# Waiting for four gathered V rows at once instead of row by row in the expert sums of a decoder-trunk kernel

## The chip, the cores and the metric

The kernel runs on one core of one Trainium2 chip. The metric is the device time of one execution in microseconds (us). The kernel before took 2316.21 us, the median of 3 runs (2313.36 to 2319.8).

## The reference

A trunk of two layers runs over 256 prompt tokens and 32 sample tokens (8 sequences of 4), width 1024, float32. Layer 0 mixes tokens with a short gated convolution, layer 1 with RWKV-7; each is followed by a PEER expert channel mixer, and that is where the change lies. Cut to it:

```python
q = (hc @ wq).reshape(-1, PEER_HEADS, D_QUERY)           # 8 heads
s1, s2 = q_first_half . k1, q_second_half . k2           # 128 scores each
v1, i1 = lax.top_k(s1, 16); v2, i2 = lax.top_k(s2, 16)
sc, ci = lax.top_k(v1[..., None] + v2, 16)               # 16 experts a head
eidx = i1[ci // 16] * 128 + i2[ci % 16]
z = gelu(einsum('cd,chkd->chk', hc, u_tab[eidx]))        # U rows, 1024 wide
coef = softmax(sc) * z
out = einsum('chk,chkd->cd', coef, v_tab[eidx])          # V rows: the "V sums"
```

Every token picks 8 x 16 experts, each a row of 1024 floats (4 KB) from a U table and one from a V table in HBM.

## The kernel before, in words

An expert layer is cut into 18 units (`UNITS`). A unit has 128 pairs of (token, head), one to a partition, and 16 experts for each (`TOPK`). So it needs 16 gathers from the U table and 16 from the V table; one gather (`gather`, L1854) is an indirect DMA on GpSimd that brings 128 rows of 4 KB, one per partition, 512 KB. In this document such a gather's tile is called a row of the V ring or of the U ring. Over both layers there are 576 U gathers and 576 V gathers. Both rings, U and V, have 8 slots (`RING`).

GpSimd issues the gathers alternately, V row k of a unit and then U row k of the next unit (`experts`, from L1863). Before a U gather it waits until VectorE is done with the slot (L1867); before a V gather until TensorE has freed it (L1874, semaphore `v_free`). In the last unit of a layer only V gathers are left.

VectorE multiplies every landed U row with the tokens' hidden states and sums (L1434), and between these it runs the top-k selection of later units. From the sums come the coefficients, which TensorE regroups (`regroup_coefs`, L592) and VectorE spreads into `ST` (L1426).

TensorE makes the V sums (`v_sums`, L644 to L654): for V row k it multiplies the weights `ST[:, k, :]` (128 x 32) with the gathered row, in two halves of 512 columns (i = 0, 1), into two PSUM banks. The 16 rows of a unit go in 4 batches of 4 (`BATCH`). The order is i = 0 for rows 0 to 3, then i = 1 for rows 0 to 3. The last of the 8 adds 4 to `v_free`, and with that GpSimd may fill those four slots again: V row 0 of batch b waits for the end of batch b - 2.

There is no scheduler. Each engine runs its program as written, and TensorE's program in a unit is: coefficients regrouped, batches 0 and 1, indices of the next unit regrouped (`regroup_indices`, L582), batches 2 and 3. The semaphore `v_landed` of a slot says that its gather has landed.

Of the kernel before, what the change touches and what calls it, by code (L numbers as in the profile page):

```python
# [28 lines left out]
RING = 8  # L29
BATCH = 4  # L30
# [123 lines left out]
def build(nc, a, out):  # L154
    with ExitStack() as ctx:
# [3 lines left out]
        def sem(name):  # L159
            return ctx.enter_context(nc.semaphore(name))  # L160
# [173 lines left out]
        v_land = [sem(f"v_landed{i}") for i in range(RING)]  # L334
# [102 lines left out]
        def v_slot(k):  # L437

            return (k + BATCH) % RING
# [49 lines left out]
        def _(pe):  # L489
# [106 lines left out]
            def experts(layer):  # L596
# [46 lines left out]

                def v_sums(lu, q):  # L644
                    u = u0 + lu
                    for i in range(2):
                        for j in range(BATCH):
                            k = BATCH * q + j
                            if i == 0:
                                pe.wait_ge(v_land[v_slot(k)], u * 32 + 16 * (k // RING + 1))  # L650
                            m = pe.matmul(ps[QUAD * j:QUAD * (j + 1), ACC_BANK + i, :], ST[:, k, :],  # L651
                                          RVV[:, v_slot(k), i * 512:(i + 1) * 512], start=(lu % 8 == 0 and q == 0),
                                          stop=(lu in TILE_ENDS and q == 3), skip_group_check=True)
                    m.then_inc(v_free, BATCH)  # L654

                v_begin(0)
                v_sums(0, 0)
                v_sums(0, 1)
                pe.wait_ge(s_q, 16 * (layer + 1))

# [22 lines left out]
                for lu in range(UNITS):  # L683
                    u = u0 + lu
                    if lu in (7, 15):
                        rows_of_h((lu + 1) // 8)
                    if lu > 0:
                        v_begin(lu)
                        v_sums(lu, 0)
                        v_sums(lu, 1)  # L690
                    if lu + 1 < UNITS:
                        regroup_indices(u + 1)
                    v_sums(lu, 2)
                    v_sums(lu, 3)
# [1263 lines left out]
```

## Time and profile before

| | before |
|---|---|
| median of 3 runs | 2316.21 us |
| profiled execution, span from first to last instruction | 2319.7 us |
| TensorE matmuls busy | 1617.8 us (70%) |
| VectorE busy | 1325.5 us (57%) |
| GpSimd busy | 1104.7 us (48%) |
| ScalarE busy | 297.2 us (13%) |
| HBM read | 712.99 MB |

The profile gives the span of its execution; no separate time of the whole call stands beside it. The span lies 3.5 us above the median of the runs and at the upper end of their range. Busy shares are averages over the stages. The V sums run in two stretches, one for each layer, about 292 to 1030 us and 1572 to 2298 us. "Clock" is the clock that TensorE was granted: 1.00 stands for 2.4 GHz and 0.50 for 1.2 GHz. The tensor `ARENA` holds the two rings and much else, so a V gather reads `ARENA<-in_peer_v,CURV`, and a matmul of the V sums `ps<-ARENA,ST`.

### The profile page before, as it was taken

To read this page: it belongs to the slowest core of one execution; us is meant where nothing else is said; L and a number is where in the kernel's file an instruction comes from. 1 tells how busy PE (TensorE), PEld (TensorE's weight loads), DVE (VectorE), ACT (ScalarE), POOL (GpSimd) and SP (SyncE) were. 2 spreads that over 40 slices of the span, in tenths; PEclk is the share of its full clock that TensorE was granted. 3 is DMA by queue.
4 is the path that set the end of the run, shared out by engine and by line. 5 is a ranking of instruction groups with operands and counts; after the bars stand their busy time and mean duration, and the time that the engine had idled before them with its cause. 6 is when DMAs were issued, how large, how long until landed. Compare 5 with 4: busy or idle time off the path is not lost.

```text
span 2319.7 us, 25971 instructions
## 1 busy us (share of the span) xinstructions
PE 1617.8 (70%) x9952; PEld 738.9 (32%) x9952; DVE 1325.5 (57%) x3282; ACT 297.2 (13%) x605; POOL 1104.7 (48%) x1218
## 2 busy tenths in 40 slices
PE   6998956665655655578967997895555666555666
PEld 3666721010100101026745996573111011010112
DVE  1032677667666666433166456557766666666643
ACT  3111110100101000011133221112010010100001
POOL 2000557777777777630000000045777777777772
PEclk9999977768777677799988997897777767778768
DMA  9664699999999999963331003459999999999995
GB/s 404 239 243 174 245 388 404 404 409 409 409 409 409 406 400 410 411 245 146 118 145 38 3 3 119 163 212 345 391 409 409 409 409 408 404 408 409 393 409 220
DMA packets 176379, 718.64 MB, mean 310 GB/s; under 512 B 19712, under 2 KB 20224, under 8 KB 169344
## 3 DMA queue, kind: packets, MB, share of 16 engines
q0 software_dynamic: 165888, 604.05, 66.0%
q1 hardware_dynamic: 8208, 106.78, 11.7%
q10 hardware_dynamic: 2160, 6.14, 0.7%
q8 instruction: 79, 1.29, 0.2%
q14 instruction: 44, 0.36, 0.0%
HBM read 712.99 MB, written 3.91 MB: 309 GB/s over the span
## 4 chain that ended last, share of the span: by engine, by line
DMA 33%; PE 32%; POOL 15%; DVE 11%; issue 7%; ACT 1%; DVEq 0%; POOLq 0%; SPq 0%; ACTq 0%
DMA ARENA<-in_peer_u,CURU 18%; PE ps L557 16%; POOL ARENA L1854 15%; DMA ARENA<-in_peer_v,CURV 13%; PE ps L651 4%; DVE ARENA L1434 3%; PE ps L807 3%; PE ps L836 1%; PE ps L516 1%; PE ps L526 1%; DMA W<-in_w_ada 1%; PE ps L844 1%; DVE ARENA L1577 1%; PE ps L542 1%; PE ps L731 1%
## 5 line engine op out<-in xcount | busy, mean ns | idle before, releaser
L651 PE MATMUL ps<-ARENA,ST 128*32 128x512 f32 x2304 | 847.7, 899 | 501.1 <-DMA ARENA<-in_peer_v,CURV 412.1
L1434 DVE SCALAR_TENSOR_TENSOR ARENA<-ARENA,ps 128x1024 f32<-128x1024 f32 x576 | 700.7, 1220 | 423.6 <-DMA ARENA<-in_peer_u,CURU 413.9
L1854 POOL DMA_INDIRECT ARENA<-in_peer_u,CURU x576 | 544.3, 945 | 578.2 <-DVE GX L1385 401.3
L1854 POOL DMA_INDIRECT ARENA<-in_peer_v,CURV x576 | 540.3, 938 | 255.1 <-issue 151.0
L651 PEld LDWEIGHTS ps<-ARENA,ST 128*32 128x32 f32 x2304 | 130.7, 135 | 1137.4 <-DMA ARENA<-in_peer_v,CURV 871.6
L557 PE MATMUL ps<-H,W 128*128 128x288 f32 x1024 | 261.4, 418 | 2.8 <-DVEq L1745 2.8
L557 PEld LDWEIGHTS ps<-H,W 128*128 128x128 f32 x1024 | 199.2, 196 | 61.5 <-issue 3.2
L1894 POOL MEMSET W<- 128x4128 f32 x1 | 3.5, 3537 | 348.7 <-PE ps L807 348.7
L1054 ACT ACTIVATE GX<-GX 128x16 f32<-128x16 f32 x36 | 7.8, 215 | 1090.2 <-DVE GX L1385 1090.1
L557 PE MATMUL ps<-ARENA,W 128*128 128x288 f32 x512 | 127.3, 412 | 0.0
L557 PEld LDWEIGHTS ps<-ARENA,W 128*128 128x128 f32 x512 | 98.8, 193 | 27.6
L807 PE MATMUL ps<-W 64*64 64x64 f32 (+1 forms) x2112 | 68.4, 223 | 10.3 <-DVEq L1225 9.8
L526 PE MATMUL ps<-W,CT 128*32 128x512 f32 x384 | 53.8, 695 | 31.2 <-DVEq L1225 13.4
L807 PEld LDWEIGHTS ps<-W 64*64 64x64 f32 (+1 forms) x2112 | 66.9, 139 | 11.7 <-DVEq L1225 11.1
L1243 DVE SCALAR_TENSOR_TENSOR GA<-ADA,PAR 128x72 f32<-128x72 f32 x4 | 0.9, 234 | 120.1 <-ACTq L1032 87.6
L1279 DVE SCALAR_TENSOR_TENSOR X<-ps,ADA,X 128x256 f32<-128x256 f32 x32 | 15.5, 483 | 93.6 <-PE ps L701 50.6
L1520 DVE SCALAR_TENSOR_TENSOR ARENA<-ARENA,PAR,H 128x288 f32<-128x288 f32 x48 | 21.8, 515 | 81.3 <-PE ps L557 80.3
L592 PE MATMUL ps<-ARENA,CONS 128*32 128x16 f32 x288 | 10.1, 204 | 81.4 <-DVE ARENA L1422 81.4
L973 ACT ACTIVATE ARENA<-ps 128x288 f32<-128x288 f32 (+3 forms) x76 | 38.2, 516 | 133.3 <-PE ps L557 85.6
L1434 DVE DVE_READ_ACCUMULATOR ARENA<-ARENA,ps 128x1 f32 x576 | 47.5, 82 | 0.0
L592 PEld LDWEIGHTS ps<-ARENA,CONS 128*32 128x32 f32 x288 | 6.4, 119 | 126.7 <-DVE ARENA L1422 125.8
L516 PE MATMUL ps<-sel,scr 128*128 128x9 f32 x120 | 21.4, 306 | 36.4 <-ACT scr L973 36.4
(250 smaller groups left out, 1474.0 us busy)
## 6 DMA issues: line engine op xcount, KB each, us to landing
W<-in_w_ada SPq DMA_DIRECT2D x24, 2048.0 KB, 11.2
W<-in_peer_wq SPq DMA_DIRECT2D x8, 2048.0 KB, 8.2
W<-in_conv_w_in SPq DMA_DIRECT2D x6, 2048.0 KB, 14.3
ARENA<-in_peer_u,CURU POOLq DMA_INDIRECT x576, 8.9
ARENA<-in_peer_v,CURV POOLq DMA_INDIRECT x576, 8.9
W<-in_conv_w_out SPq DMA_DIRECT2D x2, 2048.0 KB, 9.9
W<-in_rwkv_wr SPq DMA_DIRECT2D x2, 2048.0 KB, 14.7
W<-in_rwkv_wk SPq DMA_DIRECT2D x2, 2048.0 KB, 10.0
```

The lines of the kernel that those rows point to most:

```text
L516: m = pe.matmul(o[:, m4 * NCOND:(m4 + 1) * NCOND], ADR[j % 2][:, m4 * P:(m4 + 1) * P], sel[:, 0:NCOND], start=True, stop=True)
L526: m = pe.matmul(o[QUAD * g:QUAD * (g + 1), :], CT[:, k, 0:QUAD], W[:, t % WRING, k, :], start=(k < 4), stop=(k >= 4))
L542: m = pe.matmul(o[:, 0:TOK], ones[:], SQ[:, c, :], start=(c == 0), stop=(c == DC - 1))
L557: m = pe.matmul(o[:, 0:TOK], W[:, t % WRING, k, (m0 % 4) * P:(m0 % 4 + 1) * P], rhs[:, k, :], start=(k == 0), stop=(k == DC - 1))
L651: m = pe.matmul(ps[QUAD * j:QUAD * (j + 1), ACC_BANK + i, :], ST[:, k, :], RVV[:, v_slot(k), i * 512:(i + 1) * 512], start=(lu % 8 == 0 an ...
L731: done(pe.matmul(o[:, 0:TOK], L2[0:n, i, c * P:(c + 1) * P], LM[0:n, i, :], start=True, stop=True))
L807: m = pe.matmul(o[r, j * nb:(j + 1) * nb], left[r, j, :], right[r, j, :], start=True, stop=True)
L836: m = pe.matmul(o[rows, h % 8 * HS:h % 8 * HS + HS], left(h), right(h), start=first and h == 8 * q, stop=False, skip_group_check=True)
L844: m = pe.matmul(o[rows, j * P:(j + 1) * P], f[:, c, now], state_of(2 * tile + ch, c), start=False, stop=True, skip_group_check=True)
L973: act.activation(dst, src(o), func, **kw).then_inc(free, 1)
L1434: v.scalar_tensor_tensor(RU[:, k % RING, :], RU[:, k % RING, :], 1.0, HROW, ALU.mult, ALU.mult, accum_out=ZB[:, u % 2, k:k + 1]).then_inc( ...
L1854: pool.indirect_dma_start(ring[:, slot, :], None, tab, bass.IndirectOffsetOnAxis(ap=idx, axis=0)).then_inc(landed[slot], 16)
```

## The change

Before, each row's landing was waited for just in front of that row's first matmul. Now TensorE waits for all four landings of the batch and then runs the 8 matmuls. Matmuls, their order, the slots, the point at which they are freed and all other engines' programs stay as they are.

```diff
                 def v_sums(lu, q):
                     u = u0 + lu
+                    for k in range(BATCH * q, BATCH * q + BATCH):
+                        pe.wait_ge(v_land[v_slot(k)], u * 32 + 16 * (k // RING + 1))
                     for i in range(2):
                         for j in range(BATCH):
                             k = BATCH * q + j
-                            if i == 0:
-                                pe.wait_ge(v_land[v_slot(k)], u * 32 + 16 * (k // RING + 1))
                             m = pe.matmul(ps[QUAD * j:QUAD * (j + 1), ACC_BANK + i, :], ST[:, k, :],
```

TensorE's program, before, from the coefficients of a unit through its batches 0 and 1 to the indices of the next one (`v_landed4` is the semaphore of slot 4, and so on; `coefs_placed` says that `ST` is written):

```order
L592 MATMUL ps<-ARENA,CONS 32x16 x3
L651 MATMUL ps<-ARENA,ST 32x512 [waits v_landed4,coefs_placed]
L651 MATMUL ps<-ARENA,ST 32x512 [waits v_landed5]
L651 MATMUL ps<-ARENA,ST 32x512 [waits v_landed6]
L651 MATMUL ps<-ARENA,ST 32x512 [waits v_landed7]
L651 MATMUL ps<-ARENA,ST 32x512 x4
L651 MATMUL ps<-ARENA,ST 32x512 [waits v_landed0]
L651 MATMUL ps<-ARENA,ST 32x512 [waits v_landed1]
L651 MATMUL ps<-ARENA,ST 32x512 [waits v_landed2]
L651 MATMUL ps<-ARENA,ST 32x512 [waits v_landed3]
L651 MATMUL ps<-ARENA,ST 32x512 x4
L582 MATMUL ps<-ARENA,CONS 32x16 [waits coefs_placed,v_indices_ready,indices_spread]
```

The same place in the changed kernel:

```order
L592 MATMUL ps<-ARENA,CONS 32x16 x3
L651 MATMUL ps<-ARENA,ST 32x512 [waits v_landed6,v_landed5,v_landed7,v_landed4,coefs_placed]
L651 MATMUL ps<-ARENA,ST 32x512 x7
L651 MATMUL ps<-ARENA,ST 32x512 [waits v_landed2,v_landed3,v_landed1,v_landed0]
L651 MATMUL ps<-ARENA,ST 32x512 x7
L582 MATMUL ps<-ARENA,CONS 32x16 [waits coefs_placed,v_indices_ready,indices_spread]
```

No matmul has moved; the waits of rows 1 to 3 have come forward to row 0's matmul, so rows 0 to 2 can no longer start before row 3 is there.

## Rows read from the trace of the kernel before

**Rows 1.** Cores: span and mean granted clock.

```profile
core 0: 2319.7 us, clock 0.812
```

**Rows 2.** The page: clock, DMA share and GB/s in 40 slices.

```profile
PEclk9999977768777677799988997897777767778768
DMA  9664699999999999963331003459999999999995
GB/s 404 239 243 174 245 388 404 404 409 409 409 409 409 406 400 410 411 245 146 118 145 38 3 3 119 163 212 345 391 409 409 409 409 408 404 408 409 393 409 220
```

**Rows 3.** Waits: engine line waited for, us in total, times, longest us.

```profile
PEld ps L651 <- DMA ARENA<-in_peer_v,CURV: 871.6, 443, 12.2
...
POOL ARENA L1854 <- PE ps L651: 103.6, 81, 10.2
```

**Rows 4.** L1854, the gathers: time from issue to landing.

```profile
DMA to landing us min/median/max: 4.3/8.9/19.0
```

**Rows 5.** Windows over both stretches, L651 alone: PE, PEld, clock, DMA share, GB/s.

```profile
292.00:1030.00 738.00, 423.56 (x1152) 65.67 (x1152) 0.75 1.01 401
1572.00:2298.00 726.00, 423.65 (x1152) 65.00 (x1152) 0.75 1.01 396
```

**Rows 6.** Windows of 10.24 us in a steady stretch, L651 alone, same columns.

```profile
2220.48:2230.72 10.24, 7.39 (x20) 1.06 (x16) 0.67 1.03 410
2230.72:2240.96 10.24, 5.54 (x20) 0.78 (x16) 0.67 1.03 410
```

**Rows 7.** Timeline of PE, one steady batch: start, us, what, idle before.

```profile
2214.51 1.05 PE L651 MATMUL ps<-ARENA,ST 128*32 128x512 f32 x2 [0.69 <-DMA ARENA<-in_peer_v,CURV]
2217.08 1.91 PE L651 MATMUL ps<-ARENA,ST 128*32 128x512 f32 x2 [1.52 <-DMA ARENA<-in_peer_v,CURV]
2219.63 4.43 PE L651 MATMUL ps<-ARENA,ST 128*32 128x512 f32 x12 [0.64 <-DMA ARENA<-in_peer_v,CURV]
```

**Rows 8.** Chain of waits, the last ten passes of a later steady batch.

```profile
2270.78 3.63 PE ps L651 x10
```

**Rows 9.** Windows, L651 alone, a batch whose four rows had landed.

```profile
1621.85:1622.35 0.50, 0.43 (x4) 0.20 (x8) 0.50 1.03 418
1622.35:1623.20 0.85, 0.85 (x8) 0.20 (x4) 0.50 0.99 405
...
1624.10:1624.95 0.85, 0.85 (x8) 0.26 (x3) 0.50 1.03 414
```

**Rows 10.** Timeline of PE and of POOL around that batch.

```profile
1621.92 5.05 PE L651 MATMUL ps<-ARENA,ST 128*32 128x512 f32 x22 [1.44 <-DVE ST L1426]
...
1625.86 0.94 POOL L1854 DMA_INDIRECT ARENA<-in_peer_v,CURV  x1 [3.21 <-PE ps L651]
```

**Rows 11.** Chain of waits through layer 0's last unit: start, us, what.

```profile
1002.40 3.35 PE ps L651 x10
1006.01 0.94 POOL ARENA L1854
...
1009.73 6.03 DMA ARENA<-in_peer_v,CURV
1015.81 1.92 PE ps L651 x10
1017.99 0.93 POOL ARENA L1854
...
1021.70 6.27 DMA ARENA<-in_peer_v,CURV
1028.02 1.92 PE ps L651 x10
```

**Rows 12.** Windows of the same unit, all engines; the last three: clock, DMA share, GB/s.

```profile
1005.50:1008.90 3.40, 1.99 (x15) 0.44 (x14) 0.92 (x2) 0.00 (x0) 2.28 (x3) 1.00 0.40 105
```

**Rows 13.** Timeline of PE, a batch at full clock and the coefficients behind it.

```profile
744.50 1.90 PE L651 MATMUL ps<-ARENA,ST 128*32 128x512 f32 x10 [1.51 <-DMA ARENA<-in_peer_v,CURV]
749.73 0.31 PE L592 MATMUL ps<-ARENA,CONS 128*32 128x16 f32 x8 [3.33 <-DVE ARENA L1422]
```

## The prediction

> **What bounds the kernel now.** I read the cores first [rows 1]: one core, a span of 2319.7 us and a mean granted clock of 0.812, so TensorE spends a good part of the span at its lower clock. Then the slices [rows 2]. In the two stretches of the V sums the DMA engines are full: share 9, 400 to 411 GB/s in nearly every slice. A gather carries 128 x 4096 = 524,288 B, at 410 GB/s 1.28 us; one V and one U gather take 2.56 us, and a batch of four of each 10.24 us. The windows of 10.24 us show it: 410 GB/s and a DMA share of 1.03 in each [rows 6]. Over the two stretches the mean is 401 and 396 GB/s [rows 5].
>
> The waits come next. TensorE's weight loads wait 871.6 us for V rows, in 443 waits, so TensorE is the engine that waits, not the one waited for. But one wait points back: GpSimd waits 103.6 us in 81 places for the V sums, because it can't gather into a slot that TensorE has not freed [rows 3]. Whatever the change costs must come through this wait, or through the end of a layer, where everything behind waits for the last V sums.
>
> **What the change takes from a batch.** Take a steady batch [rows 7]. Rows arrive 2.56 us apart (2214.51, 2217.08, 2219.63), and TensorE does the two passes of each when it comes. With row 3 at 2219.63 it starts the rest. These are ten passes: two of row 3's first half and eight of the second halves. They take 1.92 us in the chain where the clock is full [rows 11], and 3.63 in a steady batch at the lower clock [rows 8]. So the question is how long 16 passes take if all of them start together, against 10.
>
> The trace of before has such batches: where `ST` is late, all four rows are there first. The one at 1621.92 shows 4 passes started in its first 0.5 us and then four more in each 0.85 us or so (8 are running in a window because each overlaps its successor) [rows 9]. GpSimd is released at 1625.86 [rows 10], 3.94 us after the start, 0.26 of which is its hop (1005.75 to 1006.01 in rows 11): 3.68 us for 16 passes at clock 0.50. The reason: row 3's own column quarter has four passes to make, two for each half, and 4 x 0.85 us and the tail of the last make 3.6. The other three quarters run beside it, with two passes left or with four. So the passes moved behind row 3 lie beside others, and at an equal clock the change costs a batch nothing: I take 0.0 us, with 3.68 - 3.63 = 0.05 as the most that these rows leave. In the batches that open a unit late (36 of 144) several rows are already in before; little changes there.
>
> The four waits stand in one place now, but three are long satisfied when the fourth comes; behind them on TensorE stand only this batch, and then L582 or L592. L592 waits 3.33 us for VectorE after a batch ends [rows 13], so a batch that ends up to that much later there delays nobody but GpSimd.
>
> **What is left is the clock.** Before, TensorE has small pieces of work every 2.56 us; after, it idles about 6.6 us or more of each 10.24 and then works 2 to 3.6. The mean clock over both stretches is 0.75 [rows 5], half of the time full. The steady windows of rows 6 have 0.67, one third full, and the burst at the end of that stretch is the 3.63 of rows 8. So even with work at every row the clock is often down when row 3 comes. Bounds for one batch: nothing, if it was slow already or stays fast; 3.63 - 1.92 = 1.7 us, if it ran at full clock and now runs wholly at half. With half of the time full the mean is at most 0.85 us a batch.
>
> The Trainium skill (TensorE: Matmul & The Clock Gate, HAM oscillation — how this bites in real kernels) speaks against the change: a loop in which the wait for the next data is longer than the burst of matmuls between has its clock taken down in each wait, and starts every burst cold. The trace agrees in part: 0.67 in rows 6, with bursts at the lower clock, but bursts at 1.92 us elsewhere in rows 11 and 13. By the rule alone every burst would cost 3.6 us; that is the first rival.
>
> **Does 0.85 us reach the end?** In the steady part it should not. A gather lands 8.9 us after its issue in the median, but 4.3 at the least [rows 4]; the 4.6 us between is queue in front of full DMA engines. A V gather issued up to 1.7 us later still finds a queue, and GpSimd, which needs 0.94 + 0.30 us for a gather against the DMA's 1.28, makes up some of it. I take +0.5 us for each layer for the few places where the queue is short, bounds 0 and +3.
>
> In the last unit of a layer there is no cover. Only V gathers are left, the DMA share falls (0.40, 105 GB/s in the window of rows 12), and the chain goes alternately through TensorE and GpSimd [rows 11]: batch ends 1005.75, gather at 1006.01, landing at 1015.8, ten passes in 1.92, gather at 1017.99, landing at 1028.0, ten passes in 1.92. Three bursts lie on this chain. The first is slow already (3.35, at most +0.3); the other two run at full clock and can each cost up to 1.7 us more. So a layer's end moves by 0 to 3.7 us. Which? The clock is 1.00 in the window behind the first burst [rows 12], and with single rows every 1.3 us or so it stays up. With the change TensorE idles 3 to 5 us between bursts, and rows 6 shows full clock for one third of such a cycle; but a dense burst may bring the clock up before it is over. I take 1.0 us for each of the two, 2.0 a layer. The work behind the layer's end is unchanged.
>
> Sum: 2 x (0.5 + 2.0) = +5.0 us; bounds 0 and 2 x (3 + 3.7) = +13.4. The profiled execution's span is 2319.7, which would become 2324.7. The runs' median lies 3.5 us below that span, so I set the change on the median: 2316.2 + 5 = 2321 us. A measurement of this kernel can hardly tell less than 0.3%, 7 us, from no change (the three runs alone span 6.4).
>
> **Rivals.**
>
> 1. Cold and dry: every burst runs at half clock, and GpSimd's gathers come so late that the DMA queue runs empty after each hitch. For it: the 81 waits of rows 3, and the stretches' means of 401 and 396 GB/s, below 410. Against: 4.6 us of queue against 1.7 of delay. Price: 2 x 3.7 at the layer ends, plus 1.7 us for, say, one hitch in a quarter of the 36 units, 15; from the point where a V gather lands later than its turn on the DMA engines. Some +12 to +22: 2328 to 2338 us.
>
> 2. Nothing reaches the end: the dense burst lifts the clock as well as single rows did, or the wait is hidden also in the last unit. For it: TensorE idles most of the time. Against: GpSimd's release there is a bare 0.26 us behind the batch's end. 2314 to 2318 us.
>
> 3. Faster: dense bursts get the full clock more often than single rows do. For it: the stretches have room, since the steady burst of rows 8 is slow now. Then 1.7 us comes off slow bursts, of which the chain holds few: the first of rows 11 and its like, some -3; if the stretches also gain 1% in GB/s from an earlier release, up to 14 us less. 2302 to 2313 us.
>
> 4. The 16 passes don't overlap. The Trainium skill (TensorE: Matmul & The Clock Gate, Part 3: Packing small matmuls — row/col tiling) says that matmuls stay strictly in program order. Were this so with two passes of one quarter in a row, each row's second pass would hold up the next row. A batch would then need some nine steps of 0.85 us, 7.7 instead of 3.6, and the 4.1 us more, three times at each of two layer ends, would give +25: 2341 us. Rows 9 and 10 say otherwise: four passes at once, and 3.6 us in all.
>
> **How the numbers follow.** Forecast (+2 to +8) 0.56, rival 1 0.15, rival 2 0.18, rival 3 0.09, rival 4 0.02. Slower by over 0.3% (above 2323.2) is rivals 1 and 4 and a fifth of the forecast: 0.27. Faster by over 0.3% (below 2309.3) is most of rival 3: 0.07. The rest, 0.66, is the same. The likeliest case's own range is 2318 to 2325; the range for 8 in 10 reaches through rival 2, and into rivals 1 and 3: 2311 to 2330.
>
> **What would show each step.** TensorE's matmuls should be busy far less, some 850 us in rows 5 becoming 144 x about 3 = 430 to 520, as single rows no longer run alone: a loss of busy time that is worth nothing. A steady batch should be one group of 16 passes, 1.9 us long at full and 3.6 at half clock. The mean clock of the stretches should fall from 0.75 to between 0.55 and 0.70, GB/s stay within 1% of 401 and 396, and GpSimd's 103.6 us of waiting for the V sums rise by 10 to 60 us. The two fast bursts at each layer's end should take 2.5 to 3.5 us. The forecast is wrong if the steady windows fall below 405 GB/s (rival 1), if the clock rises (rival 3), or if a batch takes over 4 us (rival 4).

## The result

The changed kernel took 2326.76 us, the median of 20 runs (2318.97 to 2331.2), and the kernel before 2320.81 us in 20 runs beside them and earlier (2313.36 to 2323.4). The ratio is 1.0029, 95% interval [1.0021, 1.0038]: 6.7 us slower (0.0029 x 2320.8), with 4.9 to 8.8 in the interval. The forecast was +5.0 us. Before's median is here 4.6 us above that of the three runs shown ahead of the prediction, so the change is read from the ratio. The medians alone differ by 6.0 us.

The profiled execution of the changed kernel has a span of 2328.1 us, 8.4 more than before's. Its cores, and then the page's clock, DMA and GB/s in 40 slices:

```profile
core 0: 2328.1 us, clock 0.696
```

```profile
PEclk7999975555665556669987997897655555665555
DMA  9564599999999999963331002458999999999995
GB/s 404 218 253 182 228 402 406 406 409 409 409 409 409 405 402 410 410 225 145 118 144 38 3 3 119 162 219 340 395 409 409 409 409 408 404 408 403 406 409 188
```

Against [rows 2] the clock in both stretches is 5 or 6 where it was 6 to 8, and the DMA engines are as full as before. Over the two stretches, L651 alone (busy PE, busy PEld, clock, DMA share, GB/s), and then who waited for L651 (us, times):

```profile
296.00:1034.00 738.00, 254.64 (x1152) 48.34 (x1144) 0.57 1.01 400
1578.00:2306.50 728.50, 256.26 (x1152) 48.66 (x1152) 0.57 1.00 394
```

```profile
  POOL ARENA L1854: 108.3, 92
  ACT ARENA L1086: 58.5, 4
```

The answers to [rows 5]: busy time fell from 847 to 511 us, the clock from 0.75 to 0.57, and the rate stands within 0.5%. The second fence is who waited for L651: GpSimd 108.3 us instead of the 103.6 of [rows 3], and ScalarE 58.5 us in 4 waits (51.4 in before), each at a layer's or tile's end.

A steady stretch now looks like this, in the timeline of PE (start, us, what, idle before) and in a window of 10.24 us, L651 alone:

```profile
2254.92 3.64 PE L651 MATMUL ps<-ARENA,ST 128*32 128x512 f32 x16 [6.60 <-DMA ARENA<-in_peer_v,CURV]
...
2265.17 3.64 PE L651 MATMUL ps<-ARENA,ST 128*32 128x512 f32 x16 [6.52 <-DMA ARENA<-in_peer_v,CURV]
2275.41 3.64 PE L651 MATMUL ps<-ARENA,ST 128*32 128x512 f32 x16 [6.60 <-DMA ARENA<-in_peer_v,CURV]
```

```profile
2256.18:2266.42 10.24, 3.64 (x20) 0.68 (x16) 0.50 1.03 410
```

One batch is one group of 16 passes, 3.64 us long, 10.24 us after the last one; the clock is 0.50 throughout, where [rows 6] had 0.67. And the rate is still 410 GB/s.

The chain of waits through layer 0's last unit and what follows (start, us, what), which answers to [rows 11]:

```profile
1002.97 3.68 PE ps L651 x16
1006.64 0.26 issue
1006.90 0.94 POOL ARENA L1854
...
1010.63 5.52 DMA ARENA<-in_peer_v,CURV
...
1016.28 3.67 PE ps L651 x16
...
1020.21 0.93 POOL ARENA L1854
...
1023.93 6.01 DMA ARENA<-in_peer_v,CURV
...
1030.08 3.68 PE ps L651 x16
...
1033.77 1.09 ACT ARENA L1086 x2
1034.87 0.04 issue
1034.91 1.22 PE ps L700 x4
1036.13 0.27 PE ps L701 x2
1036.40 1.01 PE ps L700 x4
...
1047.58 0.47 DVE rms L1251
```

The same links, but the two bursts of 1.92 us are now 3.67 and 3.68. From the end of the first burst to the layer's end it is 1033.76 - 1006.65 = 27.1 us, before 1029.94 - 1005.75 = 24.2. Behind it the groups of four matmuls that carry the sums back (L700) take 1.22 and 1.01 us; in before's chain they were these:

```profile
1029.96 1.09 ACT ARENA L1086 x2
1031.10 0.71 PE ps L700 x4
...
1041.84 0.47 DVE rms L1251
```

So from the layer's end to the norm (L1251) 13.8 us went by instead of 11.9. In before the chain leaves TensorE behind the first group of four and goes on through VectorE (L1279); in the changed kernel it stays with TensorE's groups. In layer 1 the clock comes back sooner and only the first group is on the chain. Its last burst, ScalarE's step behind it and ScalarE's square root in the norm, first in the changed kernel and then in before:

```profile
2302.62 3.68 PE ps L651 x16
2306.32 1.09 ACT ARENA L1086 x2
...
2319.63 0.45 ACT rms L1014
```

```profile
2298.51 1.09 ACT ARENA L1086 x2
...
2311.18 0.45 ACT rms L1014
```

There the last unit took 27.2 us against 24.1, and from the layer's end to the square root it was 13.3 against 12.7. The sum of the four places, from the two traces: last unit +2.9 in layer 0 and +3.1 in layer 1, behind it +1.9 and +0.6, 8.6 us in all before rounding; the spans differ by 8.4. That the two agree so well is in part luck: the rest of the two executions differs by 0.9 us up to layer 0's last unit and by -1.1 between the layers' places, and each is one execution of kernels whose runs spread over 10 us and more.

### The profile page after: what moved, and what is told of

It is laid out like the page before. It is cut to its first block, busy times and chain, and to the rows that moved or that the text cites. A ratio compares the mean times of both kernels' runs of the same rounds, so it can differ in the third digit from the quotient of the medians.

```text
span 2328.1 us, 26229 instructions
## 1 busy us (share of the span) xinstructions
PE 1287.3 (55%) x9952; PEld 718.0 (31%) x9952; DVE 1325.7 (57%) x3282; ACT 297.0 (13%) x605; POOL 1103.1 (47%) x1218
## 4 chain that ended last, share of the span: by engine, by line
PE 33%; DMA 30%; POOL 15%; DVE 12%; issue 7%; ACT 1%; DVEq 0%; SPq 0%; POOLq 0%; ACTq 0%
DMA ARENA<-in_peer_u,CURU 17%; PE ps L557 16%; POOL ARENA L1854 15%; DMA ARENA<-in_peer_v,CURV 12%; PE ps L651 5%; DVE ARENA L1434 4%; PE ps L807 3%; PE ps L836 1%; DMA W<-in_w_ada 1%; PE ps L516 1%; PE ps L526 1%; PE ps L542 1%; PE ps L844 1%; DVE ARENA L1577 1%; PE ps L731 1%
## 5 line engine op out<-in xcount | busy, mean ns | idle before, releaser
L651 PE MATMUL ps<-ARENA,ST 128*32 128x512 f32 x2304 | 511.3, 1036 | 851.3 <-DMA ARENA<-in_peer_v,CURV 842.9
L1854 POOL DMA_INDIRECT ARENA<-in_peer_u,CURU x576 | 542.7, 942 | 579.9 <-DVE GX L1385 403.1
L1854 POOL DMA_INDIRECT ARENA<-in_peer_v,CURV x576 | 540.3, 938 | 256.1 <-issue 147.5
L651 PEld LDWEIGHTS ps<-ARENA,ST 128*32 128x32 f32 x2304 | 97.3, 156 | 1153.9 <-issue 1148.3
L1279 DVE SCALAR_TENSOR_TENSOR X<-ps,ADA,X 128x256 f32<-128x256 f32 x32 | 15.5, 483 | 102.3 <-PE ps L701 59.5
```

What stands on the lines that cost most here:

```text
L1854: pool.indirect_dma_start(ring[:, slot, :], None, tab, bass.IndirectOffsetOnAxis(ap=idx, axis=0)).then_inc(landed[slot], 16)
```

## The experiments

All were timed beside the kernel before, whose median was 2320.4, 2321.3 and 2321.7 us in the three groups of runs. The gaps are worked out from the ratios.

**The last unit alone.**

```diff
+                    at_once = lu == UNITS - 1
+                    if at_once:
+                        for k in range(BATCH * q, BATCH * q + BATCH):
+                            pe.wait_ge(v_land[v_slot(k)], u * 32 + 16 * (k // RING + 1))
...
-                            if i == 0:
+                            if i == 0 and not at_once:
```

> Waits for all four rows only in the last unit of each layer (lu = 17), row by row in the other 17 units. Theory (the loss is made at the layers' ends, where three bursts lie on the chain between TensorE and GpSimd and the clock is now at half): the time is that of the changed kernel, +5 to +9 us over before; the two bursts that took 1.92 us in the chain take 3.5 to 3.7. Rival A (the loss comes from the steady units, where later releases thin the DMA queue): within 2 us of before. Rival B (both equally): +2 to +4 us.

2325.73 us, ratio 1.0025 [1.0013, 1.0036]: +5.8 us. Two units of 36 make nearly all of the loss. In the trace the clock of the stretches stays near before's (0.73 and 0.74, before 0.75), and the chain of layer 0's last unit is:

```profile
1012.08 3.35 PE ps L655 x16
...
1024.99 2.63 PE ps L655 x16
1027.64 1.09 ACT ARENA L1090 x2
1028.78 1.22 PE ps L704 x4
1030.26 1.01 PE ps L704 x4
```

The bursts (L655 here) are 3.35 and 2.63 us, less than the 3.5 to 3.7 expected, since the clock was up in part of each; in layer 1 both took 3.67. Behind the layers' ends more was paid than in the changed kernel: 2.5 and 3.3 us. The four places come to 10.1 us, while this execution is 6.5 us longer than before's; up to layer 0's last unit, where nothing was changed, it was 3.5 us ahead. So much can two executions differ by themselves. The theory holds and rival A falls; of rival B's +2 to +4 us, the interval of +3.0 to +8.4 leaves the upper half, and the runs further down decide.

**All but the last unit.**

```diff
-                    at_once = lu == UNITS - 1
+                    at_once = lu < UNITS - 1
```

> The mirror of the kernel with the last unit alone: waits for all four rows in units 0 to 16 of each layer, row by row in unit 17. Theory: the steady units have a queue of some 4.6 us before the DMA engines, so nothing of their later releases reaches the end: within 2 us of before, although the clock of the stretches falls from 0.75 to about 0.60 as in the changed kernel. The burst that opens the last unit's chain may be 0.3 us longer in each layer. Rival A (thin DMA queue): +5 to +9 us. Rival B: +2 to +4 us.

2320.69 us, ratio 1.0004 [0.9995, 1.0013]: no change that can be told, -1.2 to +3.0 us. Windows over most of both stretches, the work on `ST` alone (PE, PEld, DVE, ACT, clock, DMA share, GB/s):

```profile
296.00:1010.00 714.00, 235.63 (x1092) 46.06 (x1086) 11.66 (x17) 0.00 (x0) 0.60 1.02 405
1578.00:2260.00 682.00, 229.78 (x1036) 44.25 (x1040) 10.97 (x16) 0.00 (x0) 0.60 1.01 402
```

At a clock of 0.60, 34 units of batches that wait and end later cost nothing that shows. Rival 1 of the prediction falls with that.

**Fillers that keep TensorE active.** Waits as in the changed kernel, and one idle matmul at each of rows 0 to 2:

```diff
+        ZW = sb("ZW", [QUAD])
...
+                    for j in range(BATCH):
+                        k = BATCH * q + j
+                        pe.wait_ge(v_land[v_slot(k)], u * 32 + 16 * (k // RING + 1))
+                        if j < BATCH - 1:
+                            pe.matmul(ps[QUAD * j:QUAD * (j + 1), ACC_BANK, :], ZW[:], RVV[:, v_slot(k), 0:512],
+                                      start=(lu % 8 == 0 and q == 0), stop=False, skip_group_check=True)
```

> All four rows are waited for and then all 16 passes run, as in the changed kernel, but rows 0 to 2 each also start one matmul more (two passes, weights of zeros, into the same sum, which it leaves as it is) as soon as they land. So TensorE is as active between bursts as before and the batch's own work is as late as in the changed kernel. Theory (the cost is the clock, not the later start): the clock returns to 0.70 to 0.80, the last bursts to 1.9 us, and the time to within 3 us of before. Rival (the cost is that 16 passes instead of 10 follow row 3): the time stays at +5 to +9 us with the clock back up.

2293.74 us, ratio 0.9888 [0.9873, 0.9902]: 26 us faster than before, which neither theory had. The experiment had changed two things. The rate in the stretches was up to 419 GB/s instead of 409:

```profile
GB/s 408 225 257 185 206 393 410 419 419 419 419 419 419 418 412 419 418 246 140 118 147 38 3 3 121 165 184 329 394 419 419 420 419 419 413 417 416 416 418 219
```

The tensor `ZW`, 128 bytes a partition, lay ahead of the weights' buffer, the rings and some small tensors, and so moved them. The next two runs take the two changes apart.

**Only the place of the rings.** Before, with an unused tensor of 128 bytes:

```diff
         ones = sb("ones", [P])
+        PAD = sb("PAD", [32])
```

> Before, with one unused tensor of 128 bytes a partition in front of the weights' buffer and the rings, which moves both by 128 bytes and does nothing else. The filler run came out 1.1% faster than before, and in its trace nearly every 4096-byte packet of the gathers took 159 ns against a mean of 163.5 ns in before; it had such a tensor too. Theory (the place of the rings in the on-chip memory sets the packets' time): 419 GB/s in the stretches instead of 409, and 20 to 30 us less than before. Rival (the filler matmuls did it): no change, within 3 us.

2289.88 us, ratio 0.9864 [0.9849, 0.9879]: 31.6 us faster. The page has the same 419 GB/s, and the gathers' queue takes a smaller share of the engines in a shorter span, 65.3% of 2289.8 us against 66.0% of 2319.7, 2.3% less time for the same bytes:

```profile
q0 software_dynamic: 165888, 604.05, 65.3%
```

**The fillers with the rings in their place.**

```diff
         COUT = sb("COUT", [DC, 18])
+        ZW = sb("ZW", [QUAD])
```

> The filler kernel again, but with its tensor of zeros behind all others, so that weights and rings lie where they lie in before. Theory (what the changed kernel loses is TensorE's clock): clock of the stretches 0.75 to 0.80, the last units' bursts near 1.9 us, packets as in before (mean 163.5 ns), time within 3 us of before. Rival A (the start of 16 passes behind row 3 costs it, whatever the clock): +5 to +9 us. Rival B (the fillers, not the place, made the earlier run fast): 20 to 30 us less.

2323.76 us, ratio 1.0013 [1.0003, 1.0022]: +3.0 us [0.7, 5.1], less than half of the loss. The clock over most of the stretches is 0.79 and 0.77:

```profile
296.00:1010.00 714.00, 194.11 (x1085) 35.92 (x1075) 11.66 (x17) 0.00 (x0) 0.79 1.02 404
1578.00:2260.00 682.00, 199.83 (x1034) 36.33 (x1027) 10.97 (x16) 0.00 (x0) 0.77 1.01 400
```

The clock is back and over half of the loss gone, by the medians, so the theory holds in the main; the interval's upper end just reaches rival A's +5. Whether the fillers' own work costs the rest, this run doesn't tell. The next one bears on it.

**Fillers in the last unit alone.**

```diff
-                        if j < BATCH - 1:
+                        if j < BATCH - 1 and lu == UNITS - 1:
```

> All four rows waited for everywhere, as in the changed kernel, and only in the last unit of each layer do rows 0 to 2 start one idle matmul more (weights of zeros) when they land; its tensor lies behind all others, so nothing is moved. Theory (the changed kernel's loss is the half clock in each layer's last unit and just behind it): last unit at clock 0.9 to 1.0, from the last ST to the layer's end 23 to 24 us again instead of 27.0, 12.4 and 12.7 us from there to the norm, and the time within 3 us of before, with the stretches' mean clock still near 0.60. Rival (the loss is in the wait itself): +5 to +9 us.

2322.03 us, ratio 1.0002 [0.9993, 1.0011], -1.6 to +2.6 us: the loss is gone, while all 36 units wait for four rows. The chain of waits of layer 0 (the V sums are L656, the matmuls behind them L705) and a window with all engines (the last three: clock, DMA share, GB/s):

```profile
1017.03 1.97 PE ps L656 x16
...
1029.31 1.97 PE ps L656 x16
1031.31 1.09 ACT ARENA L1091 x2
1032.44 0.71 PE ps L705 x4
```

```profile
1022.00:1027.00 5.00, 3.49 (x20) 0.77 (x20) 0.00 (x0) 0.00 (x0) 1.63 (x2) 1.00 0.90 298
```

Sixteen passes behind row 3 take 1.97 us at full clock, against 1.92 for ten: behind row 3 the wait itself costs 0.05 us, the half clock 1.7. The last units took 24.9 and 23.4 us, against 24.2 and 24.1 in before and 27.1 and 27.2 in the changed kernel. With this run and the two on single units, rival B of the first two experiments falls too. The same window in the changed kernel:

```profile
1022.00:1027.00 5.00, 3.64 (x16) 0.68 (x16) 0.00 (x0) 0.00 (x0) 2.25 (x3) 0.50 0.86 279
```

**How much the steady queue covers.** Before, with two idle matmuls more in row 3's column quarter in units 0 to 16, which take 1.7 us more at full and 3.4 at half clock:

```diff
+                        if i == 0 and lu < UNITS - 1:
+                            for _ in range(2):
+                                pe.matmul(ps[QUAD * 3:QUAD * 4, ACC_BANK, :], ZW[:], RVV[:, v_slot(k), 0:512],
+                                          start=False, stop=False, skip_group_check=True)
```

> Before, row by row, but in units 0 to 16 each batch carries two matmuls more (four passes, weights of zeros) in row 3's column quarter, ahead of the second halves, so that each steady batch ends 1.7 us (full clock) to 3.4 us (half) later; the last unit is untouched. Theory (4.6 us of queue before the DMA engines cover a later release in the steady units): within 5 us of before. Rival A (a later release reaches the DMA engines there): 34 releases a layer, each two batches apart on the chain, times 1.7 to 3.4 us: +50 us or more. Between the two it shows how much of the queue is really there.

2338.28 us, ratio 1.0079 [1.0065, 1.0094]: +18.3 us, between the two. But the batches did not end 1.7 to 3.4 us later than in before, since the idle matmuls also raised the clock. Layer 1, the work on `ST` alone (PE, PEld, DVE, ACT, clock, DMA share, GB/s):

```profile
1578.00:2260.00 682.00, 403.03 (x1042) 57.35 (x1038) 10.97 (x16) 0.00 (x0) 0.85 1.00 395
```

The same window has a clock of 0.74 and 401 GB/s in before. Of each of the units 0 to 16, take batches 1 to 3, 102 in all, and the time from the start of row 3 to the batch's end (in the changed kernel, from the start of the burst). Its mean is 3.2 us in before, 3.6 in the changed kernel and 4.5 here. So 136 batches that end 1.3 us later, some 175 us, lengthen the kernel by 18, a tenth of that. GpSimd's wait for the V sums rose only from 103.6 to 115.8 us:

```profile
POOL ARENA L1860 <- PE ps L652: 115.8, 82, 10.6
```

So the cover is real, but my 4.6 us (median less least landing time) promised too much: the 0.4 us a batch of the change cost nothing that shows, 1.3 us a batch cost 18 us. In the profiled execution, 13.3 us longer than before's, the last units take no part in it: 12.7 us are there when layer 1's begins.

**Slots freed row by row.**

```diff
-                    for i in range(2):
-                        for j in range(BATCH):
-                            k = BATCH * q + j
-                            if i == 0:
-                                pe.wait_ge(v_land[v_slot(k)], u * 32 + 16 * (k // RING + 1))
+                    for j in range(BATCH):
+                        k = BATCH * q + j
+                        pe.wait_ge(v_land[v_slot(k)], u * 32 + 16 * (k // RING + 1))
+                        for i in range(2):
                             m = pe.matmul(...)
-                    m.then_inc(v_free, BATCH)
+                        m.then_inc(v_free, 1)
```

> Row by row in full: when row j lands, both its halves are multiplied and its one slot is freed at once (v_free + 1) instead of four slots with the batch. The rest is before. Theory (in the last unit the chain goes through the release of a whole batch): GpSimd no longer waits for row 3 and the burst, the last unit's V gathers follow each other at 1.24 to 1.28 us, each layer's end comes 5 to 8 us earlier, and the time is 8 to 16 us less than before; in the steady units nothing changes, since they are at the DMA's rate. Rival (the last unit is bound by the landing time and the tail, not by the release): within 4 us of before.

2315.58 us, ratio 0.9982 [0.9973, 0.9991]: 4.2 us faster [2.1, 6.3], half of the least that I expected. The chain of layer 0's last unit, and two windows in it (all engines; clock, DMA share, GB/s):

```profile
998.24 12.29 DMA ARENA<-in_peer_v,CURV
1010.52 0.04 issue
1010.57 15.70 PE ps L650 x48
1026.29 1.09 ACT ARENA L1085 x2
```

```profile
1012.00:1016.00 4.00, 4.00 (x15) 1.07 (x12) 0.00 (x0) 0.00 (x0) 3.00 (x4) 1.00 0.92 323
1016.00:1020.00 4.00, 4.00 (x15) 1.18 (x13) 0.00 (x0) 0.00 (x0) 1.87 (x2) 1.00 0.96 351
```

GpSimd's wait for a whole batch is off the chain. The 48 passes look like work in a row, but TensorE still waits for each row: in the trace the last twelve rows land at 1010.52, 1011.77, 1013.03 and so on to 1024.31 us, 1.25 us apart, and each row's first pass starts 0.04 or 0.05 us behind its landing, while its predecessor's four passes still run in another column quarter. So in place of the release it is the pace of the landings that bounds the unit, with the DMA engines at a share of 0.92 and 0.96, and behind the last landing there are still 2.0 us of passes. The two layers' last units became 1.9 and 2.7 us shorter in this trace, where I expected 5 to 8 each. The clock of the stretches rose to 0.91.

**Row by row, with the rings moved.** The kernel above with the 128-byte tensor:

```diff
+        PAD = sb("PAD", [32])
```

> Slots freed row by row, and rings moved by 128 bytes. Theory (both gains are separate: one is the release in the last units and the clock, 5 us as measured, the other the packets): 25 to 35 us less than before. Rival (they overlap, since with faster packets GpSimd's 1.24 us a gather is the bound and not the DMA's 1.25): 20 to 27 us less, as for the moved rings alone.

2281.96 us, ratio 0.983 [0.9814, 0.9846]: 39.5 us faster than before, the fastest kernel here. The gains add up at least (31.6 + 4.2 = 35.8, at the lower end of the interval's 35.7 to 43.2), the rival's 20 to 27 us falls, and the theory's upper bound of 35 us was too low.

**A move by 256 bytes.** Before with:

```diff
+        PAD = sb("PAD", [64])
```

> Before with an unused tensor of 256 bytes a partition where the 128-byte one stood. Theory A (rings must not start on before's address modulo 256; a shift by 256 brings the same remainder): no gain, packets at 163.5 ns and within 3 us of before. Theory B (the remainder modulo 512 or any move counts): packets at 159 ns and 25 to 35 us less.

2319.72 us, ratio 0.9996 [0.9987, 1.0005]: nothing. The packets take 163.7 ns in the mean, as in before. Theory A holds as far as three places can show it (0, 128 and 256 bytes): the two that are alike modulo 256 behave alike. No other shift was run.

**The change with the rings moved.** The changed kernel with:

```diff
+        PAD = sb("PAD", [32])
```

> The changed kernel with rings and weights moved by 128 bytes, beside before. The moved rings alone gave 31 us less. Theory (the price of the change is the clock in the last units, and does not depend on the DMA's rate): 31 - 7, so 22 to 27 us less than before. Rival (at a faster DMA rate GpSimd's 1.24 us a gather leaves less queue, so later releases now reach the steady units too): 5 to 20 us less.

2298.72 us, ratio 0.9905 [0.989, 0.992]: 22.1 us faster than before. Against the moved rings alone (0.9864) the change costs 0.41%, 9.5 us; the two ratios' intervals leave 2.6 to 16.5. The theory's 22 to 27 is met at its edge, but the gain's interval, 18.6 to 25.5 us, also reaches the rival's 5 to 20; whether the price rises with the DMA's rate is not settled.

## Why the prediction was right, and where it was off

**The batch by itself: right.** At an equal clock the burst behind row 3 is 0.05 us longer (1.97 against 1.92 at full clock, 3.67 or 3.68 against 3.63 at half). Left out was 0.1 us more in front of it: in the changed kernel's chains 0.14 us lie between a landing and the burst, in before's 0.04 or 0.05.

**The steady part costs nothing: right, for a narrower reason than given.** The run with the change in all units but the last shows it: 1.0004. The forecast's +0.5 us a layer is too small to be told from nothing there (-1.2 to +3.0 us). What the queue had to cover was little: in before 60 of the 102 batches above already took over 3.4 us behind row 3, so the change made them 0.4 us longer in the mean, not the 0.85 allowed. That 4.6 us of queue stand in front of every gather was an overestimate: in the run with longer bursts, 1.3 us a batch did reach the end in part.

**The layers' last units: the right place, sized too small.** The step "1.0 us for each of the two, 2.0 a layer" was taken halfway between no cost and 1.7, in the hope that a dense burst brings the clock up before it is over. It measured 1.75 in the chain for each of layer 0's two (3.67 and 3.68), all at half clock, and 2.9 and 3.1 us a layer, since the landings behind a later gather came somewhat sooner (5.52 and 6.01 us against 6.03 and 6.27). That is the first rival's clock without its dry queue. "There is no cover" was also too strong: it rested on a share of 0.40 in one window of 3.4 us, while before's DMA share was 0.78, 0.97, 0.94 and 0.85 in four windows of about 5 us from 1006.9 to 1027, and 0.8 of the 3.5 us was made up by faster landings. The Trainium skill's rule (TensorE: Matmul & The Clock Gate, HAM oscillation — how this bites in real kernels), that every burst starts cold when the wait between is long, fits the changed kernel's steady window above, 0.50 from start to end; over both stretches it fits nearly every burst, not each (of the 102 batches, 93 took over 3.4 us and 4 under 2.2).

**"The work behind the layer's end is unchanged": wrong.** Its instructions are, but they begin at the clock that the last burst leaves. The residual's transposes (L700) took 1.22 and 1.01 us a group in layer 0 instead of 0.71 and less, +1.9 us, and +0.6 in layer 1. With the two terms set right the sum is 2.9 + 3.1 + 1.9 + 0.6, 8.6 before rounding, in the profiled execution, where the forecast had 5.0; the ratio says 6.7 [4.9, 8.8]. That the forecast's 5.0 lies so close to the measured change is in part luck, since its terms erred both ways: 1.0 for steady units that cost nothing that shows, 4.0 for last units that cost 6.0 in the trace, and 0 for what cost 2.6 behind them.

**Rivals.** Cold and dry: cold yes, dry no. Nothing reaches the end: refuted by the last unit alone. Faster: the clock fell. Passes that don't overlap: 16 in 3.64 us.

**The signs named.** Busy time fell to 511 us (forecast 430 to 520) and the clock to 0.57 (0.55 to 0.70). GpSimd's wait should have risen by 10 to 60 us and rose by 4.7. The last bursts should have taken 2.5 to 3.5 us and took 3.7. That less than 0.3% could hardly be told from no change was too cautious: 20 runs of each kernel tell 0.29% [0.21, 0.38].

## What to carry to other kernels

An engine that waits most of the time still has stretches where its latency is the chain: find where the covering resource (here the full DMA queue) is thin, here the last round of a loop, and price a change there. When a change makes TensorE's work rarer and denser, as here, price its bursts and the work just behind them at the lower clock. And an experiment that allocates a tensor moves what is allocated behind it; put it last, or run the move alone.

## What was not expected of the hardware

Moving the rings and the weights' buffer by 128 bytes a partition made the kernel 1.4% faster (0.9864 [0.9849, 0.9879]); by 256 bytes, not (0.9996). The packets of 4096 bytes that gathers write took 159 ns in almost every case in the moved kernels (5097 of the 5108 that start between 650 and 700 us of the filler run), and nearly all 159 to 172 ns, 163.5 in the mean, in before; the rate rose from 409 to 419 GB/s. Which of the tensors that moved has to lie so was not tried; nearly all packets of this size are the rings' (147456 of 147584).

A burst of 16 passes of 3.64 us in every 10.24 left the clock at 0.50 in the steady window above, while ten passes of the same length, with single rows of two passes between, had it at 0.67 in [rows 6]. Elsewhere in the stretches the clock did rise, but seldom while it was of use: in units 0 to 16 of both layers it was full for 199 of 1404 us, and for only 15 of the 484 us in which the bursts ran. The mean of 0.57 thus overstates what the bursts got.
